# MLP up-projections by seven products of 2x2 blocks (Strassen's algorithm), sums of weight blocks on GpSimd, norm factor moved to the residual

## The chip, the cores and the metric

One core of a Trainium2 chip runs the whole program in one launch. The metric is the device time of one execution in microseconds, the median of several executions. The engines named below are PE (TensorE), DVE (VectorE), ACT (ScalarE), POOL (GpSimd) and SP (SyncE, which here only issues DMAs). All inputs and outputs are fp32.

## The reference

Two layers of a decoder trunk are applied to 512 prompt tokens and to 8 x 4 sample tokens that share all weights, so that every projection sees 544 tokens. Layer 0 mixes by sliding-window attention, layer 1 by a short gated convolution, both beside a cross-attention into 256 memory tokens. Behind the mixer each layer has the MLP that this case is about:

```python
def _rms_norm(x, g):
    xf = x.astype(jnp.float32)
    y = xf * lax.rsqrt(jnp.mean(xf * xf, axis=-1, keepdims=True) + EPS) * g.astype(jnp.float32)
    return y.astype(x.dtype)
...
        x = x + o @ p["w_out"][i]
        hm = _rms_norm(x, p["norm_mlp"][i])
        x = x + jnp.square(jax.nn.relu(hm @ p["w_up"][i])) @ p["w_down"][i]
```

D_MODEL is 1024 and D_FF is 4096: `w_up[i]` is 1024 x 4096 and `w_down[i]` 4096 x 1024.

## The kernel before

Activations lie transposed in SBUF: features on the 128 partitions (KC = 8 chunks of 128), 544 tokens along the free axis. `X` is the residual stream. PSUM holds at most 512 fp32 columns in a bank, so a result of 544 tokens takes two banks of 272 (HALF) each; `zps[0]` and `zps[1]` are two such pairs and take turns.

A plain fp32 product is replaced by three products of a rounded type (float32r): each operand is split into a high part (a copy that rounds) and a low part (value minus high part), and hi·hi + lo·hi + hi·lo is accumulated. ACT makes the high parts (the helper `copy`, L972), DVE the low ones (L705 for weights, L745 and L825 for activations).

Weights come in duos of 256 output columns: SP loads 1 MB into `stage[:, d]` (d = 0 or 1; `weights`, L373), ACT copies it to `w_hi[:, d]` (`split_hi`), DVE subtracts into `w_lo[:, d]` (`split_lo`, L705) and by that frees the stage for the next load. Two duos make a quad q with panels p = 0 to 3. A panel (`panel`, L419) makes 128 output features for all tokens: 8 chunks k, 3 part products, 2 halves of the tokens, thus 48 matmuls of 128x272.

The MLP of a layer runs in four groups (GROUPS) of 1024 hidden features. A group has eight up panels and then eight down panels. Behind each up panel DVE computes max(z, 0) times the norm factor `rstd` (L836), ACT squares it (L1077) and copies the high part (L972), DVE subtracts the low part (`hidden_lo`, L825). Behind each down panel DVE adds the result to `X` (`residual`, L753). The norm factor is not known when the first up panel starts: POOL sums the squares of `X` during the out-projection, PE sums over partitions (`colsum`), ACT takes the root and DVE the reciprocal while the second panel runs. The groups of a layer are a hardware loop on PE, and on DVE and ACT the first and the last group stand outside it.

The order on every engine is that of the code; engines meet only at semaphores. The functions that the change touches, with the line numbers of the profile:

## Time and profile before

| what | value |
|---|---|
| median of 3 executions | 1240.2 us (1237.94 to 1240.45) |
| the profiled execution | 1238.45 us, its span 1236.7 us |
| PE busy (matmuls) | 1203.8 us, 97% of the span |
| DVE busy | 595.4 us, 48% |
| ACT busy | 396.8 us, 32% |
| POOL busy | 216.3 us, 17% |
| weight loads | 92 DMAs of 1 MB, 4.9 us each to landing |

The busy times are shares of the whole span and mix stages with different limits; those of the MLP stages stand in the rows below. Instructions that PE runs one behind another overlap, so that the mean duration of a matmul is longer than the distance from one to the next.

### The profile page before, as it was taken

Reading aid. Unit: us, or ns where it says so; the run is one execution under the profiler, and the core shown is the slowest. Engines: PE = TensorE matmul, PEld = TensorE weight load, DVE = VectorE, ACT = ScalarE, POOL = GpSimd, SP = SyncE. Lnnn points to the kernel's source line nnn. Section 1 sums busy time; section 2 is a strip of 40 time slices with the busy share of each in tenths; the row PEclk is TensorE's granted clock in tenths of the full one; section 3 lists DMA queues with packets and bytes.
Section 4 is the critical chain, followed back from the end, with each engine's and each line's share of the span. In section 5 each row is a group of like instructions: output and inputs, shape, how many; then the busy total and the mean of one; then the engine's idle time right before and its main releaser. Section 6 shows DMA issues by size and latency. Waiting matters only on the chain.

```text
span 1236.7 us, 21836 instructions
## 1 busy us (share of the span) xinstructions
PE 1203.8 (97%) x9436; PEld 1164.1 (94%) x9436; DVE 595.4 (48%) x749; ACT 396.8 (32%) x578; POOL 216.3 (17%) x198
## 2 busy tenths in 40 slices
PE   4899899999999999999999999999999999999998
PEld 4899656999999999999999999999999999999998
DVE  7899765454333423424456645655342432333331
ACT  7332676324213213313332223323321421321320
POOL 7736644330000000000041212242000000000000
PEclk9999889999999999999999999999999999999999
DMA  7433431322222222221222322221222222122221
GB/s 276 164 107 114 140 116 56 137 103 68 103 75 97 97 75 92 77 102 68 102 75 96 137 69 69 70 103 68 103 79 93 75 98 102 68 102 77 93 95 45
DMA packets 22853, 120.16 MB, mean 97 GB/s; under 512 B 2676, under 2 KB 6644, under 8 KB 9732
## 3 DMA queue, kind: packets, MB, share of 16 engines
q1 hardware_dynamic: 17892, 100.93, 23.5%
q0 software_dynamic: 1632, 10.54, 2.3%
q10 hardware_dynamic: 3264, 7.74, 1.8%
q8 instruction: 50, 0.82, 0.3%
q14 instruction: 15, 0.12, 0.0%
HBM read 111.29 MB, written 5.69 MB: 95 GB/s over the span
## 4 chain that ended last, share of the span: by engine, by line
PE 87%; DVE 8%; POOL 1%; DMA 1%; issue 1%; ACT 1%; ACTq 0%; DVEq 0%; POOLq 0%
PE zps L419 80%; DVE tmp L730 2%; DVE w_lo L705 2%; PE tps L528 2%; PE ops L556 1%; PE ops L588 1%; PE zps L483 1%; DVE act_lo L858 1%; POOL sm L1246 1%; DVE act_lo L745 1%; DMA tmp<-z 1%; DVE z L715 0%; PE ops L572 0%; DVE rstd L722 0%; DVE sm L777 0%
## 5 line engine op out<-in xcount | busy, mean ns | idle before, releaser
L419 PE MATMUL zps<-act_hi,w_hi 128*128 128x272 f32 (+1 forms) x2880 | 608.0, 290 | 2.5 <-DVE w_lo L870 2.2
L419 PE MATMUL zps<-act_hi,w_lo 128*128 128x272 f32 (+1 forms) x2880 | 601.9, 289 | 0.0
L419 PE MATMUL zps<-act_lo,w_hi 128*128 128x272 f32 (+1 forms) x2880 | 600.2, 288 | 0.0
L419 PEld LDWEIGHTS zps<-act_hi,w_hi 128*128 128x128 f32 x2880 | 457.0, 189 | 7.5 <-DVE w_lo L870 2.9
L419 PEld LDWEIGHTS zps<-act_lo,w_hi 128*128 128x128 f32 x2880 | 456.3, 189 | 0.1
L419 PEld LDWEIGHTS zps<-act_hi,w_lo 128*128 128x128 f32 x2880 | 453.3, 189 | 0.0
L705 DVE TENSOR_TENSOR w_lo<-w_stage,w_hi 128x2048 fp32r<-128x2048 f32 x91 | 216.6, 2380 | 127.4 <-ACT w_hi L972 127.3
L972 ACT ACTIVATE w_hi<-w_stage 128x2048 fp32r<-128x2048 f32 (+1 forms) x93 | 175.5, 1888 | 277.1 <-PE zps L419 249.4
L753 DVE TENSOR_TENSOR x_res<-zps,x_res 128x544 f32<-128x544 f32 x80 | 57.9, 724 | 227.1 <-PE zps L419 226.3
L1077 ACT ACTIVATE tmp<-tmp 128x544 f32<-128x544 f32 x64 | 42.3, 661 | 246.9 <-DVE tmp L836 246.9
L836 DVE SCALAR_TENSOR_TENSOR tmp<-zps,rstd 128x544 f32<-128x544 f32 x64 | 46.2, 722 | 152.4 <-PE zps L419 152.4
L1246 POOL TENSOR_SCALAR sm<-sm,st 128x256 f32<-128x256 f32 (+2 forms) x55 | 54.5, 1003 | 117.1 <-DVE st L784 117.0
L1221 POOL TENSOR_TENSOR pacc<-x_res 128x544 f32<-128x544 f32 x4 | 4.9, 1214 | 363.4 <-DVE x_res L753 363.4
L972 ACT ACTIVATE act_hi<-x_res,con 128x544 fp32r<-128x544 f32 x32 | 23.9, 747 | 103.3 <-DVE x_res L753 103.3
L730 DVE RECIPROCAL tmp<-tmp 128x544 f32<-128x544 f32 (+1 forms) x16 | 49.5, 3097 | 8.0 <-ACT tmp L989 8.0
L1015 ACT ACTIVATE sm<-sm,st 128x257 f32<-128x257 f32 (+3 forms) x88 | 42.0, 480 | 29.4 <-DVE st L777 29.3
L1224 POOL TENSOR_TENSOR pacc<-pacc,psq 128x544 f32<-128x544 f32 x28 | 50.2, 1793 | 2.2
L825 DVE TENSOR_TENSOR act_lo<-tmp,act_hi 128x544 fp32r<-128x544 f32 x64 | 45.9, 717 | 6.3 <-ACT act_hi L972 6.3
L1223 POOL TENSOR_TENSOR psq<-x_res 128x544 f32<-128x544 f32 x28 | 33.8, 1208 | 69.8 <-DVE x_res L753 69.3
L972 ACT ACTIVATE act_hi<-tmp 128x544 fp32r<-128x544 f32 x64 | 42.2, 659 | 2.0
L745 DVE SCALAR_TENSOR_TENSOR act_lo<-x_res,con,act_hi 128x544 fp32r<-128x544 f32 x32 | 32.4, 1012 | 21.3 <-ACT act_hi L972 21.3
L972 ACT ACTIVATE pt<-tps 128x512 f32<-128x512 f32 (+1 forms) x41 | 22.4, 559 | 37.1 <-PE tps L528 37.0
(116 smaller groups left out, 530.2 us busy)
## 6 DMA issues: line engine op xcount, KB each, us to landing
w_stage<-wst SPq DMA_DIRECT2D x92, 1024.0 KB, 4.9
kx<-xkT POOLq DMA_DIRECT2D x4, 1024.0 KB, 5.3
vx<-xv POOLq DMA_DIRECT2D x4, 1024.0 KB, 7.0
x_res<-xT ACTq DMA_DIRECT2D x1, 2176.0 KB, 11.0
tmp<-z ACTq DMA_DIRECT2D x32, 68.0 KB, 2.0
yT<-x_res ACTq DMA_DIRECT2D x8, 272.0 KB, 2.0
memx<-memT SPq DMA_DIRECT2D x2, 512.0 KB, 4.7
vb<-swav POOLq DMA_DIRECT2D x1, 1024.0 KB, 7.5
```

Source lines behind the costliest of these rows:

```text
L419: mm = pe.matmul(zps[slot][:, h, 0:n], w_[:, d, k, w:w + 128], r_[:, k, c0 + h * n:c0 + (h + 1) * n], start=(j == 0 and i == 0), stop=(j = ...
L705: dve.tensor_tensor(w_lo[:, d], stage[:, d], w_hi[:, d].bitcast(f32), ALU.subtract).then_inc(w_los[d], 1)
L730: link(dve.reciprocal(tmp[:, 3, 0:cols], tmp[:, 2, 0:cols]))
L745: dve.scalar_tensor_tensor(out=lo[:, k, :], in0=X[:, k, :], scalar=gain(norm, k), in1=hi[:, k, :].bitcast(f32), op0=ALU.mult, op1=ALU.subt ...
L753: dve.tensor_tensor(halves(X[:, m, :]), zp(p % 2), halves(X[:, m, :]), ALU.add).then_inc(z_free[p % 2], 1)
L825: dve.tensor_tensor(lo[:, m, :], tmp[:, 3 + m % 2, :], hi[:, m, :].bitcast(f32), ALU.subtract).then_inc(u_lo, 1)
L836: dve.scalar_tensor_tensor(out=halves(tmp[:, m % 2, :]), in0=zp(m % 2), scalar=0.0, in1=halves(rstd[:, :]), op0=ALU.max, op1=ALU.mult).the ...
L972: return act.activation(out, in_, ACT.Copy, **kw)
L1015: ins = act.activation(sm[b][:, u, 0:w], sm[b][:, u, 0:w], ACT.Exp, bias=st[:, b, 0, u:u + 1], scale=-1.0, accum_out=st[:, b, 1, u:u + 1])
L1077: act.activation(tmp[:, 3 + m % 2, :], tmp[:, m % 2, :], ACT.Square).then_inc(u_sq, 1)
L1224: ins = pool.tensor_tensor(pacc[:, 0:cols], pacc[:, 0:cols], psq[:, 0:cols], ALU.add)
L1246: ins = pool.tensor_scalar(sm[at][:, u, 0:w], sm[at][:, u, 0:w], st[:, at, 2, u:u + 1], None, ALU.mult)
```

## The change

Only the up-projections, what prepares their operands and what takes their results are written anew; the down-projections and everything outside of the MLPs and the out-projections ahead of them stay.

- A duo (1024 inputs, 256 outputs) is seen as a 2x2 block matrix: two halves of 128 outputs by even and odd input chunks. The activations are a 2x2 block matrix too: even and odd chunks by the two halves of 272 tokens. In the variant of Strassen's algorithm with shared sums, seven products of such blocks take the place of eight. A product (`product`) is 4 chunks by 3 part products, thus 12 matmuls of 128x272 into one bank.
- The weight forms are A11, A12, A22 of the duo and four sums S1 to S4, made by POOL (`sums_12`, `sums_34`: four additions of 128x512 a duo into `wsum`). ACT and DVE split forms in place of whole duos (`hi_s12`, `hi_s34`, `hi_a11`, `hi_a12_a22` and the same with `lo_`). The forms lie where `w_hi` and `w_lo` lie.
- The activation forms (B11, D5, D6, T4, B21, B22, D7) are made once a layer, during the out-projection (`raw_even`, `raw_odd`, `form_hi`, `form_lo`), without the norm factor.
- The results of a duo are put together from products in PSUM and copies of partial sums: ACT copies t1, u2 and u5 out of PSUM, DVE adds (`take_c11`, `take_c12`, `take_c22`). One of the four result blocks stays in PSUM and is read by ACT (`relu_21`).
- relu and square are applied to unscaled values. The factor, now 1/(mean square + eps), is multiplied in at each down panel (`scaled_residual`), so that the residual there takes two DVE instructions in place of one.
- POOL loads the keys of the second layer's cross-attention (`kxs`) behind the first MLP in place of ahead of it, since the activation forms lie there.

The core of the diff (line numbers are not those of the profile):

```diff
+        W_A11, W_S1, W_S2, W_A12, W_A22, W_S3, W_S4 = 0, 1, 2, 4, 5, 6, 7
+        X_D5, X_D7, X_B21, X_B22, X_D6, X_T4, X_B11 = range(7)
+        PRODUCTS = {1: (W_A11, X_B11), 2: (W_A12, X_B21), 3: (W_S4, X_B22), 4: (W_A22, X_T4), 5: (W_S1, X_D5),
+                    6: (W_S2, X_D6), 7: (W_S3, X_D7)}
+        X_STEP = {1: 1, 5: 2, 6: 3, 2: 4, 3: 4, 7: 5, 4: 3}
...
+            def product(i, bank, l, begin, fresh, done):
+                fw, fx = PRODUCTS[i]
+                for a in range(KC // 2):
+                    if fresh:
+                        pe.wait_ge(x_los, 20 * l + 5 * a + X_STEP[i])
+                    for j, (pw, px) in enumerate(((0, 0), (0, 1), (1, 0))):
+                        mm = pe.matmul(bank, wf_hl[pw][:, fw, a, :], x_form(l, px, fx, a)[:, 0, :], start=(begin and a == 0 and j == 0),
+                                       stop=(a == KC // 2 - 1 and j == 2), skip_group_check=True)
+                mm.then_inc(done, 1)
...
+            def product_6(l, u, n, fresh):
+                pe.wait_ge(t1_out, u + 1)
+                product(6, bank_b(n), l, False, fresh, prod[6])
...
+            def product_7(l, u, n, fresh):
+                pe.wait_ge(w_lo_s34, u + 1)
+                pe.wait_ge(u2_out, u + 1)
+                product(7, bank_b(n), l, False, fresh, prod[7])
+            def product_3(l, u, n, fresh):
+                pe.wait_ge(u5_out, u + 1)
+                product(3, bank_c(n), l, False, fresh, z_full[0])
+            def product_4(l, u, n, fresh):
+                pe.wait_ge(c22_out, u + 1)
+                product(4, bank_b(n), l, False, fresh, z_full[1])
+            def mlp_group(q, l, u0, early=False, fresh=False, stat=None):
+                product_1(q, l, u0, 0, fresh)
+                for n in range(4):
+                    u, new = u0 + n, fresh and n == 0
+                    product_5(q, l, u, n, new)
+                    product_6(l, u, n, new)
+                    if n < 3:
+                        product_1(q, l, u + 1, n + 1, False)
+                        product_7(l, u, n, new)
+                        product_2(q, l, u, n, new, early)
+                    else:
+                        product_2(q, l, u, n, new, early)
+                        product_7(l, u, n, new)
+                    product_3(l, u, n, new)
+                    product_4(l, u, n, new)
+                if stat:
+                    colsum(stat, NT)
                 for m in range(8):
-                    panel(q + m // 4, m % 4, *act_hl[1 - l], ready=first if m == 0 else None)
-                    if m == 0 and stat:
-                        colsum(stat, NT)
-                for m in range(8):
-                    panel(q + (2 + m // 4), m % 4, *act_hl[l], ready=(lambda k: (u_lo, u0 + (k + 1))) if m == 0 else None)
-
...
+            def raw_odd(l, norm, a):
+                x0, x1, g0, g1 = X[:, 2 * a, :], X[:, 2 * a + 1, :], gain(norm, 2 * a), gain(norm, 2 * a + 1)
+                dve.scalar_tensor_tensor(out=x_tmp(a, T_D7), in0=x1[:, HALF:NT], scalar=g1, in1=x_tmp(a, T_Y),
+                                         op0=ALU.mult, op1=ALU.subtract).then_inc(x_raw, 1)
+                dve.wait_ge(x_raw, 16 * l + 4 * a + 2)
+                link(dve.scalar_tensor_tensor(out=x_tmp(a, T_D6), in0=x0[:, 0:HALF], scalar=g0, in1=x_tmp(a, T_D7),
+                                              op0=ALU.mult, op1=ALU.add))
+                dve.scalar_tensor_tensor(out=x_tmp(a, T_T4), in0=x1[:, 0:HALF], scalar=g1, in1=x_tmp(a, T_D6),
+                                         op0=ALU.mult, op1=ALU.subtract).then_inc(x_raw, 2)
...
+            def take_c11(u, n):
+                dve.wait_ge(t1_out, u + 1)
+                dve.wait_ge(prod[2], u + 1)
+                dve.tensor_tensor(half_tmp(0, 0), bank_a(n), t1_buf(n), ALU.add).then_inc(c11_out, 1)
+            def take_c12(q, u, n):
+                dve.wait_ge(u2_out, u + 1)
+                dve.wait_ge(z_full[0], q * 2 + (n + 1))
+                dve.tensor_tensor(half_tmp(0, 1), bank_c(n), u2_buf(n), ALU.add).then_inc(z_free[0], 1)
+            def take_c22(u, n):
+                dve.wait_ge(u5_out, u + 1)
+                dve.wait_ge(prod[7], u + 1)
+                dve.tensor_tensor(c22_buf, bank_b(n), u5_buf, ALU.add).then_inc(c22_out, 1)
+                dve.wait_ge(c22_out, u + 1)
+                dve.scalar_tensor_tensor(out=half_tmp(4, 1), in0=c22_buf, scalar=0.0, in1=c22_buf, op0=ALU.min,
+                                         op1=ALU.mult).then_inc(h2_out, 1)
...
+            def mlp_group(q, l, u0, y0, stat=None, then=None, more=True):
+                for n in range(4):
+                    u = u0 + n
+                    lo_s34(u)
+                    lo_a12_a22(q, n)
+                    if n == 0:
+                        lo_a11(u + 1, 1)
+                    else:
+                        hidden_lo(l, u0 * 2 + 2 * (n - 1), 2 * (n - 1))
+                    if n < 3:
+                        lo_s12(u + 1)
+                    else:
+                        split_lo(q + 2, 0)
+                    if n:
+                        hidden_lo(l, u0 * 2 + 2 * (n - 1) + 1, 2 * (n - 1) + 1)
+                    take_c22(u, n)
+                    take_c11(u, n)
+                    if n < 2:
+                        lo_a11(u + 2, n + 2)
+                    take_c12(q, u, n)
+                for i in range(2):
+                    hidden_lo(l, u0 * 2 + 6 + i, 6 + i)
...
+                    p = scaled_residual(q + 2, m)
+                    dve.wait_ge(y_mul, y0 + (m + 1))
+                    dve.tensor_tensor(X[:, m, :], tmp[:, 0, :], X[:, m, :], ALU.add).then_inc(z_free[p % 2], 1)
+                    dve.wait_ge(z_free[p % 2], (q + (2 + m // 4)) * 2 + (p // 2 + 1))
...
+            def hi_a11(q, u, n):
+                act.wait_ge(w_in[n % 2], (q + n // 2) * 16 + 16)
+                if n == 0:
+                    act.wait_ge(z_full[1], q * 2 - 1)
+                else:
+                    act.wait_ge(prod[1], u)
+                copy(w_form(0, W_A11)[:, 0], w_block(n % 2, 0, 0)).then_inc(w_hi_a11, 1)
+            def hi_a12_a22(q, u, n):
+                d = n % 2
+                act.wait_ge(w_sum34, u + 1)
+                act.wait_ge(w_in[d], (q + n // 2) * 16 + 16)
+                act.wait_ge(z_full[1], q * 2 + n)
+                src = stage[:, d].rearrange("p (a b) (f n) -> p b f a n", b=2, f=2)[:, 1]
+                copy(w_form(0, W_A12, 2), src).then_inc(w_his[d], 1)
...
+            def mlp_group(q, l, u0, early=False, then=None, last=False, more=True):
+                for n in range(4):
+                    u = u0 + n
+                    if n == 0:
+                        copy_t1(u, 0, early)
+                    hi_s34(q, u, n)
+                    if n:
+                        squared_1(q, u - 1, u0 * 2 + 2 * (n - 1), n - 1, early)
+                        relu_21(q, u0 * 2 + 2 * (n - 1), n - 1, early)
+                    hi_a12_a22(q, u, n)
+                    if n == 0:
+                        hi_a11(q, u + 1, 1)
+                    else:
+                        hidden_1_hi(l, u - 1, n - 1)
+                    copy_u5(u, n, early)
+                    copy_u2(q, u, n)
+                    if n < 3:
+                        hi_s12(q, u + 1, n + 1)
+                    else:
+                        act.wait_ge(w_in[0], (q + 2) * 16 + 16)
+                        act.wait_ge(prod[6], u + 1)
+                        copy(w_hi[:, 0], stage[:, 0]).then_inc(w_his[0], 1)
+                    if n:
+                        square_21(q, u - 1, n - 1)
+                        hidden_2_hi(q, l, u - 1, n - 1)
+                    if n < 3:
+                        copy_t1(u + 1, n + 1, early)
+                    if n < 2:
+                        hi_a11(q, u + 2, n + 2)
+                squared_1(q, u0 + 3, u0 * 2 + 6, 3, early)
+                relu_21(q, u0 * 2 + 6, 3, early)
+                hidden_1_hi(l, u0 + 3, 3)
+                square_21(q, u0 + 3, 3)
+                hidden_2_hi(q, l, u0 + 3, 3)
...
+            def sums_12(q, u, n):
+                d = n % 2
+                pool.wait_ge(w_in[d], (q + n // 2) * 16 + 16)
+                if not isinstance(u, int) or u > 0:
+                    pool.wait_ge(w_lo_s12, u)
+                pool.tensor_tensor(wsum[:, 0], w_block(d, 1, 0), w_block(d, 1, 1), ALU.add).then_inc(w_sum1, 1)
+                pool.wait_ge(w_sum1, u + 1)
+                pool.tensor_tensor(wsum[:, 1], wsum[:, 0], w_block(d, 0, 0), ALU.add).then_inc(w_sum12, 1)
+            def sums_34(q, u, n):
+                d = n % 2
+                if not isinstance(u, int) or u > 0:
+                    pool.wait_ge(w_lo_s34, u)
+                pool.tensor_tensor(wsum[:, 2], w_block(d, 0, 0), w_block(d, 1, 0), ALU.add)
+                pool.wait_ge(w_sum12, u + 1)
+                pool.tensor_tensor(wsum[:, 3], wsum[:, 1], w_block(d, 0, 1), ALU.add).then_inc(w_sum34, 1)
```

In the ACT fences below, `act_hi`, `w_hi` and `wf_64` are high parts of activations, of plain weights and of weight forms, `w_sum` the sums of POOL. In the DVE fences `act_lo`, `w_lo` and `wf_65` are the low parts. `zps` and `ops` are PSUM.

ACT at the start of a group of layer 0, before: the high part of a whole duo, then square and high part of the first panels.

```order
L972 ACTIVATE w_hi<-w_stage 128x2048
L1077 ACTIVATE tmp<-tmp 128x544
L972 ACTIVATE act_hi<-tmp 128x544
L1077 ACTIVATE tmp<-tmp 128x544
L972 ACTIVATE act_hi<-tmp 128x544
```

ACT at the same place now, from the copy t1 of the first product on.

```order
L1212 ACTIVATE tmp<-zps 128x272
L1212 ACTIVATE wf_64<-w_sum 128x1024
L1212 ACTIVATE wf_64<-w_stage 128x1024
L1212 ACTIVATE wf_64<-w_stage 128x512
L1212 ACTIVATE tmp<-zps 128x272 x2
L1212 ACTIVATE wf_64<-w_sum 128x1024
```

The high part of A11 of the second duo (128x512) now stands behind the t1 copy and two copies of 128x1024; before, one copy of 128x2048 served two panels.

DVE during one duo in the middle of the up-projection (two panels), before.

```order
L705 TENSOR_TENSOR w_lo<-w_stage,w_hi 128x2048
L836 SCALAR_TENSOR_TENSOR tmp<-zps,rstd 128x544
L825 TENSOR_TENSOR act_lo<-tmp,act_hi 128x544
L836 SCALAR_TENSOR_TENSOR tmp<-zps,rstd 128x544
L825 TENSOR_TENSOR act_lo<-tmp,act_hi 128x544
```

DVE during one duo now (the second of a group, n = 1).

```order
L841 TENSOR_TENSOR wf_65<-w_sum,wf_64 128x1024
L852 TENSOR_TENSOR wf_65<-w_stage,wf_64 128x1024
L1019 TENSOR_TENSOR act_lo<-tmp,act_hi 128x544
L837 TENSOR_TENSOR wf_65<-w_sum,wf_64 128x1024
L1019 TENSOR_TENSOR act_lo<-tmp,act_hi 128x544
L1035 TENSOR_TENSOR tmp<-zps,tmp 128x272
L1037 SCALAR_TENSOR_TENSOR tmp<-tmp 128x272
L1025 TENSOR_TENSOR tmp<-ops,tmp 128x272
L845 TENSOR_TENSOR wf_65<-w_stage,wf_64 128x512
L1030 TENSOR_TENSOR tmp<-zps,tmp 128x272
```

Five instructions have become ten; seven of them read both operands from SBUF, before three did.

POOL during one duo now; before it had no instruction there.

```order
L1593 TENSOR_TENSOR w_sum<-w_stage 128x512
L1595 TENSOR_TENSOR w_sum<-w_sum,w_stage 128x512
L1601 TENSOR_TENSOR w_sum<-w_stage 128x512
L1603 TENSOR_TENSOR w_sum<-w_sum,w_stage 128x512
```

The four additions stand behind the waits for the load of the duo and for the low parts of the duo ahead.

## Rows read from the trace of the kernel before

**Rows 1.** Page, part 1: busy time, share of the span and instructions
```profile
PE 1203.8 (97%) x9436; PEld 1164.1 (94%) x9436; DVE 595.4 (48%) x749; ACT 396.8 (32%) x578; POOL 216.3 (17%) x198
```
**Rows 2.** Chain that ended last, pieces in order: start us, us, what
```profile
274.32 384.86 PE zps L419 x3072
...
854.57 378.85 PE zps L419 x3024
1233.45 0.72 DVE x_res L753
```
**Rows 3.** One group of layer 0: busy PE, PEld, DVE, ACT, POOL, clock, DMA
```profile
371.00:467.00 96.00, 96.00 (x769) 96.00 (x768) 34.52 (x33) 25.44 (x24) 0.00 (x0) 1.00 0.26 88
```
**Rows 4.** Timeline, mem panels of 256 columns: start us, us, engine line op
```profile
44.39 0.28 PE L419 MATMUL zps<-act_lo,w_hi 128*128 128x256 f32 x1
...
46.98 0.28 PE L419 MATMUL zps<-act_hi,w_lo 128*128 128x256 f32 x1
```
**Rows 5.** Groups by form: xcount | busy, mean ns | idle before, releaser
```profile
L705 DVE TENSOR_TENSOR w_lo<-w_stage,w_hi 128x2048 fp32r<-128x2048 f32 x91 | 216.6, 2380 | 127.4 <-ACT w_hi L972 127.3
L836 DVE SCALAR_TENSOR_TENSOR tmp<-zps,rstd 128x544 f32<-128x544 f32 x64 | 46.2, 722 | 152.4 <-PE zps L419 152.4
L1077 ACT ACTIVATE tmp<-tmp 128x544 f32<-128x544 f32 x64 | 42.3, 661 | 246.9 <-DVE tmp L836 246.9
L717 DVE TENSOR_TENSOR tmp<-zps,rstd 128x256 f32<-128x256 f32 x8 | 3.3, 414 | 0.0
L972 ACT ACTIVATE pt<-tps 128x256 f32<-128x256 f32 x6 | 2.2, 375 | 2.5 <-PE tps L528 2.5
L972 ACT ACTIVATE w_hi<-w_stage 128x1024 fp32r<-128x1024 f32 x2 | 2.0, 1039 | 0.0
```
**Rows 6.** Timeline, DVE and POOL beside each other at the program's start
```profile
7.04 1.89 POOL L1261 TENSOR_TENSOR msq<-memx 128x1024 f32<-128x1024 f32 x1
9.01 2.41 POOL L1263 TENSOR_TENSOR msq<-msq 128x1024 f32<-128x1024 f32 x1
9.14 2.57 DVE L858 SCALAR_TENSOR_TENSOR act_lo<-memx,con,act_hi 128x256 fp32r<-128x256 f32 x1
...
11.50 1.33 POOL L1263 TENSOR_TENSOR msq<-msq 128x512 f32<-128x512 f32 x1
...
15.96 1.21 DVE L870 TENSOR_TENSOR w_lo<-w_stage,w_hi 128x1024 fp32r<-128x1024 f32 x1
```
**Rows 7.** Timeline, a weight split of DVE beside POOL, and DVE reading PSUM
```profile
29.66 3.17 DVE L705 TENSOR_TENSOR w_lo<-w_stage,w_hi 128x2048 fp32r<-128x2048 f32 x1
30.77 3.28 POOL L1224 TENSOR_TENSOR pacc<-pacc,psq 128x544 f32<-128x544 f32 x1
...
32.77 0.41 DVE L717 TENSOR_TENSOR tmp<-zps,rstd 128x256 f32<-128x256 f32 x1
```
**Rows 8.** Timeline, end of a down panel: who starts behind whom
```profile
364.11 0.41 PE L419 MATMUL zps<-act_hi,w_lo 128*128 128x272 f32 x2
364.36 0.41 PE L419 MATMUL zps<-act_hi,w_hi 128*128 128x272 f32 x2
364.56 1.92 ACT L972 ACTIVATE w_hi<-w_stage 128x2048 fp32r<-128x2048 f32 x1 [10.05 <-PE zps L419]
366.51 2.29 DVE L705 TENSOR_TENSOR w_lo<-w_stage,w_hi 128x2048 fp32r<-128x2048 f32 x1 [1.22 <-ACT w_hi L972]
368.97 0.33 SPq L373 DMA_DIRECT2D w_stage<-wst  x1
```
**Rows 9.** Loads of weights during the first MLP, from issue
```profile
DMA to landing us min/median/max: 4.8/4.9/6.4
```
**Rows 10.** PE's longest idle time ahead of a restart in the memory panels
```profile
39.31 0.66 PE L454 MATMUL ops<-con,tmp 128*128 128x128 f32 x2 [2.78 <-DVE memv L739]
```
**Rows 11.** PE in two single microseconds behind it: busy (x), clock
```profile
41.00:42.00 1.00, 1.00 (x7) 0.50 0.00 0
45.00:46.00 1.00, 1.00 (x11) 1.00 1.02 434
```

320 lines of the change are left out of this document (258 added, 62 removed).

## The prediction, written before the changed kernel ran

> **What bounds the kernel now.** I read the page's busy times first, then the chain of waits, then one group in windows. PE is busy for 97% of the span [rows 1]. The chain shows why: from 274.3 us on it is one piece of 3072 matmuls on PE in 384.86 us, and the same in the second MLP with 3024 in 378.85 us; behind the last one comes a single DVE instruction [rows 2]. That is 125.3 ns from one 128x272 matmul to the next, without a gap. In one group (96 us) PE has no idle time, DVE works 34.5 us, ACT 25.4 us and POOL nothing [rows 3]. So matmuls taken out of the MLPs come off the time one for one, as long as DVE, ACT and POOL keep PE fed.
>
> **What is removed.** A duo of the up-projection costs 96 matmuls before and 7 x 12 = 84 now. There are 4 duos a group, 4 groups, 2 layers, thus 32 duos and 384 matmuls fewer: 384 x 0.1253 = 48.1 us. A product takes 12 x 0.1253 = 1.50 us, the seven of a duo 10.5 us where two panels took 12.0. A product now writes one bank 12 times running, where a panel alternated between two. The memory panels did that already: 22 steps from 44.39 to 46.98 us, 118 ns each for 256 columns [rows 4], so I take no loss for it.
>
> **What is added, duo by duo.** Durations: DVE 0.72 us for 544 columns, 0.41 for 256 out of PSUM [rows 5], 1.21 for 1024 [rows 6]; on that line 0.69 for 512 and 0.43 for 272. ACT 1.04 for 1024, 0.66 for 544, 0.375 for 256 [rows 5]; so 0.63 for 512 and 0.39 for 272. POOL 1.33 for 512 [rows 6].
> ACT per duo: three forms of 1024, four of 544, five of 272, one of 512 = 3.1 + 2.6 + 2.0 + 0.6 = 8.3 us. DVE: 3 x 1.21 + 2 x 0.72 + 0.69 + 4 x 0.43 = 7.5 us. POOL: 4 x 1.33 = 5.3 us. Each alone is under 10.5 us, but three things couple them.
>
> First, DVE and POOL don't run beside each other when DVE reads two operands from SBUF. A DVE instruction of 256 elements issued at 9.14 us took 2.57 us and ended at 11.71, 0.29 behind the POOL addition that ended at 11.42; the next POOL addition, issued at 11.50, ended at 12.83, 1.12 us behind that DVE instruction [rows 6]. At 30.77 us a POOL addition took 3.28 us beside a DVE split that ended at 32.83, but a DVE instruction reading PSUM went through in 0.41 us while POOL ran [rows 7]. So there is one path that one of them holds for a whole instruction, and who waits gets it next. A DVE instruction holds it for its duration less 0.13 us (0.29 of the 0.41 us of 256 columns), POOL for 1.12 of 1.33. Per duo DVE holds it 3 x 1.07 + 0.53 + 2 x 0.57 + 0.28 = 5.2 us and POOL 4 x 1.12 = 4.5: 9.7 of 10.5 us. The Trainium skill (SBUF — State Buffer, section "SBUF: two separate sides") calls this an exclusive lock for the whole instruction, between GpSimd and a DVE instruction with two SBUF inputs, and no sharing of bandwidth. By proportional sharing instead, no one would queue behind a whole instruction and the sum below would be about 20 us lower, the second case. The trace agrees with the lock, by the 2.57 us.
>
> Second, the load that refills a weight stage is issued 0.17 us behind the split that frees it [rows 8] and lands 4.9 us later [rows 9]. Third, a result is seen 0.2 us behind the start of PE's next matmul, and ACT to DVE takes 0.03 us [rows 8]; instructions queued on one engine start 0.1 us before the one ahead ends.
>
> **The start of a group.** Count from the start of product 1 of the first duo. ACT copies t1 at 1.7 to 2.1, then the high parts of S3/S4 (to 3.1), A12/A22 (4.0) and A11 of the second duo (4.6). DVE makes the low parts of S3/S4 by 4.3 and of A12/A22 by 5.4. POOL's third addition has waited for the path since 4.6 and holds it to 6.6, so that the low part of A11 ends at 7.1. PE has done products 1, 5 and 6 at 4.5 and now needs it: 2.6 us idle. Bounds: 1.5 us if DVE goes first, 3.7 us if two additions come between.
>
> **The middle duos.** The chain is: DVE's last result of duo n-1 (c12) at x, counted from product 5 of duo n; ACT relu, square, relu of the block in PSUM, A12/A22, a high part, u5 and u2 end at x + 3.85; product 7 wants u2 at 4.5. So PE waits if x is over 0.65. Laid out with the path, x is -0.4, +0.4 and -0.8 for n = 1, 2, 3: no stall, but 0.25 us from one. For n = 2 it is the reload that makes x late: stage free at 3.5, filled at 8.6, high part 9.25, POOL's addition ahead of DVE to 10.0, low part 10.6, c12 10.9.
>
> **The last duo of a group.** There product 2 comes third and wants the low parts of A12/A22 at 3.0; they end at 3.5, 0.56 us lost. DVE then has the split of the first down duo, 2.29 us alone [rows 8], ahead of c22, which product 4 waits for: 8.75 against 8.1, 0.70 us. Together 1.3 us. The hidden values and the second down duo come in time (low part of chunk 6 is needed 4.5 us into panel 0 and made at 3.7). One group: 42.1 + 2.6 + 1.3 = 46.0 us where 48.1 stood.
>
> **The start of a layer's MLP.** With chunk 7 of the residual come three DVE instructions, three high and three low parts; ACT gets to t1 at 5.5 (1.7 in other groups). Product 6 starts at 5.9, A11's low part is ready at 10.9: 6.4 us idle instead of 2.6, thus 3.8 more, twice. Bounds 2 and 6 each.
>
> **The rest.** PE's clock: after 2.78 us idle at 39.3 us [rows 10] the granted clock was 0.50, that is 1.2 GHz, and 7 matmuls started in a microsecond instead of 11 [rows 11], 4 x 0.118 = 0.5 us lost per microsecond. It was full again by 45 us, so a drop costs between 0.5 and 2.5 us; I take 1.2. The stalls above are as long. I take 4 us for 3 or 4 drops in 10 stalls, between 0 and 12. The end: the last residual takes two instructions of 0.72 us, +0.75. In the down panels DVE has 2 x 0.72 a panel of 6.0 us, hidden by it. The root on ACT goes, the reciprocal moves into the first down panels with a margin of 2 us. The keys that load later are needed 24 us after.
>
> **The sum**, against the profiled execution of 1238.45 us (its median is 1240.2, 1.75 more): -48.1 + 8 x 2.6 (20.8) + 8 x 1.3 (10.4) + 2 x 3.8 (7.6) + 4 + 0.75 = -4.6 us, thus 1233.9, and 1236 on the scale of the median. Nine tenths of what the arithmetic saves go back in waits.
>
> **Rivals.**
> *A clear gain (30%).* DVE gets the path first at the group starts and no clock falls: 8 x 1.5 = 12 for the starts, 2 x 2 for the layers, 0.7 x 8 = 6 at the last duos, 0.75: -25 us, 1215 us. For it: DVE's next instruction is issued before the one ahead ends. Against it: POOL's addition issued at 9.01 us had the path ahead of the DVE instruction issued at 9.14 [rows 6], and here POOL waits first.
> *The middle duos stall (26%, slower).* Place: product 7 of duos 1 to 3 waiting for u2; it decides from x over 0.65. With POOL additions of 1.8 us, as they would be if each waited 0.5 us for the path, the path is held or waited for 9.7 + 2 = 11.7 us a duo, 1.2 us over PE's 10.5. On 24 duos (n = 1 to 3) 29 us, less the margin of 0.25 each: +23 us, 1259 us.
> *Waits cost sequencer time (6%, slower).* ACT waits for two or three semaphores ahead of most instructions, in the loop against registers. On ACT's 13 instructions a duo with 0.1 us each it is 9.6 of 10.5 us, and the chain to u2 0.5 us longer: about 0.3 us on 24 duos, 1243 us. Against it: the groups in the hardware loop kept PE as busy as any, 96.0 of 96 us [rows 3].
> *PE is slower in a product (3%, slower).* If it went as 150 ns instead of 125, 2688 matmuls would cost 67 us and the time be 1303. Rows 4 speak against it.
>
> **Chances.** The forecast case has 35%, with its own range 1226 to 1246; the time predicted is 1236. Differences under 0.2% (2.5 us) can't be told from none here. Of the forecast case 19 points of the 35 are faster by more than that, 10 within it, 6 slower. Faster is then 0.30 + 0.19 = 0.49, the same 0.10, slower 0.26 + 0.06 + 0.03 + 0.06 = 0.41. The range for 8 in 10 is 1213 to 1262 us, which holds the other cases but the slowest and the better end of the first.
>
> **What would show it.** PE's matmuls 384 fewer; in each group an idle time of PE of about 2.6 us ahead of the second product 1, released by DVE's low part of A11 (in the first group of a layer more); DVE splits and POOL additions longer than 1.21 and 1.33 us by each other; product 7 of the middle duos without a wait. Wrong would be: product 7 waiting for ACT's u2 in every duo, POOL not overlapping with DVE longer than alone, or PE idle under 1 us at the group starts.

## The result and the profile after

The changed kernel takes 1264.4 us (median of 4 executions, 1258.7 to 1269.3) against 1240.3 us of the kernel before (1237.9 to 1241.5): a ratio of 1.0195, 95% interval 1.0146 to 1.0244. It is 24 us slower. The prediction said 1236 us, in a range of 1213 to 1262; the time lies outside of it, and above the kernel before, where a time 4 us below it was forecast. The profiled execution took 1261.96 us, with a span of 1260.0.

The page of the kernel after, from its parts 1 (busy time, share, instructions), 2 (granted clock of TensorE in tenths, 40 slices) and 4 (the chain):

```profile
PE 1178.6 (94%) x9052; PEld 1131.2 (90%) x9052; DVE 830.7 (66%) x1039; ACT 501.2 (40%) x855; POOL 416.8 (33%) x326
...
PEclk9999899978999999999999999997999999999999
...
PE 69%; DVE 17%; issue 4%; ACT 4%; POOL 3%; DMA 1%; ACTq 0%; DVEq 0%; POOLq 0%; SPq 0%
```

Against [rows 1] PE has 384 matmuls fewer, as said, and works 25 us less (1203.8 before), where 48 us of matmuls went: much of the rest is matmuls that now run at the lower clock, as shown below. DVE went from 595.4 to 830.7 us and POOL from 216.3 to 416.8. The chain, nearly all PE before [rows 2], now goes through DVE for 17%.

**Where in the program.** The instruction that adds a chunk to the residual is a clock for both kernels: it stands once behind every panel of an out-projection or a down-projection. DVE's timeline of the kernel before, the first layer (start us, us, engine, line, operation): first and last chunk of the out-projection, last of the first down-projection, last of the layer.

```profile
225.33 0.72 DVE L753 TENSOR_TENSOR x_res<-zps,x_res 128x544 f32<-128x544 f32 x1 [1.41 <-PE zps L419]
...
267.43 0.72 DVE L753 TENSOR_TENSOR x_res<-zps,x_res 128x544 f32<-128x544 f32 x1 [3.47 <-PE zps L419]
...
364.56 0.73 DVE L753 TENSOR_TENSOR x_res<-zps,x_res 128x544 f32<-128x544 f32 x1 [5.29 <-PE zps L419]
...
653.20 0.72 DVE L753 TENSOR_TENSOR x_res<-zps,x_res 128x544 f32<-128x544 f32 x1 [3.47 <-PE zps L419]
```

The same four of the kernel after (in the down-projections it is the second of two instructions now):

```profile
222.00 0.73 DVE L896 TENSOR_TENSOR x_res<-zps,x_res 128x544 f32<-128x544 f32 x1 [1.40 <-PE zps L478]
...
272.07 0.71 DVE L896 TENSOR_TENSOR x_res<-zps,x_res 128x544 f32<-128x544 f32 x1
...
376.28 0.72 DVE L1082 TENSOR_TENSOR x_res<-tmp,x_res 128x544 f32<-128x544 f32 x1
...
663.53 0.72 DVE L1082 TENSOR_TENSOR x_res<-tmp,x_res 128x544 f32<-128x544 f32 x1
```

Their differences, for both layers, beside the change that the prediction's terms give for the same stretch (us; the clock's 4 us and the end's 0.75 had no place in it). Since the stamp in a down-projection is now the second of two instructions, about 0.75 us of the change to the end of group 0 is the stamp and not a delay of PE:

| stretch | before | after, layer 0 / 1 | change | predicted change |
|---|---|---|---|---|
| out-projection, chunk 0 to 7 | 42.1 / 40.6 | 50.1 / 48.7 | +8.0 / +8.1 | 0 |
| to the end of group 0 | 97.1 | 104.2 / 104.2 | +7.1 each | -6.0 + 2.6 + 1.3 + 3.8 = +1.7 |
| groups 1 to 3 | 288.6 | 287.3 / 286.6 | -1.4 / -2.0 | 3 x (-6.0 + 2.6 + 1.3) = -6.3 |
| a layer | 427.9 / 426.4 | 441.5 / 439.6 | +13.7 / +13.2 | -4.6 |

The two layers together went from 854.3 to 881.1 us. Below I call this sum the two layers' time. It is the better measure of an edit in it, since the program ahead of the first out-projection, nearly the same code in all kernels here, ended between 221 and 231 us from one profile to another.

**What stands there.** First the second half of an out-projection and the start of the MLP, in windows (stretch, us, busy us and count of PE, PEld, DVE, ACT, POOL, then the clock, share of the DMA engines, GB/s):

```profile
242.00:256.00 14.00, 13.41 (x108) 13.22 (x107) 11.98 (x15) 4.38 (x6) 5.44 (x4) 1.00 0.23 82
256.00:270.00 14.00, 10.25 (x80) 9.84 (x79) 12.78 (x13) 4.15 (x7) 9.17 (x7) 0.99 0.02 5
270.00:284.20 14.20, 6.85 (x27) 6.21 (x27) 13.03 (x13) 5.94 (x10) 9.80 (x8) 0.50 0.05 6
```

DVE is busy for 12 to 13 of 14 us in all three. PE's rows show when it starves, and that it isn't during the out-projection:

```profile
266.51 1.37 PE L678 MATMUL zps<-xf,wf 128*128 128x272 f32 x9 [1.63 <-DVE wf L845]
270.76 3.77 PE L678 MATMUL zps<-xf,wf 128*128 128x272 f32 x15 [2.88 <-DVE xf L993]
279.20 3.09 PE L678 MATMUL zps<-xf,wf 128*128 128x272 f32 x12 [4.67 <-ACT tmp L1212]
284.21 5.81 PE L678 MATMUL zps<-xf,wf 128*128 128x272 f32 x24 [1.93 <-DVE wf L845]
```

PE ended the eighth panel at 264.9 us, with one wait of 0.59 us on the way. DVE added that panel to the residual only at 272.07, 7.2 us later; in the kernel before it came within 0.2 us of the panel's end. So the +8.0 us of the table is a backlog of DVE. PE pays for it behind its last panel, with four waits of 11.1 us in all, and in the waits it falls to the lower clock (0.50, 1.2 GHz, from 270.7 to about 290 us). The 15, 12 and 24 matmuls at that clock, and the 12 behind them (1.93 us), take about 6 us longer than such groups take at full clock in v5a (3.2 us for 24, 1.75 for 12), by my estimate. The second layer shows the same rows within 0.1 us.

One pair of panels shows what DVE does. From DVE's and POOL's timelines:

```profile
238.96 1.21 DVE L971 SCALAR_TENSOR_TENSOR tmp<-x_res,con,tmp 128x272 f32<-128x272 f32 x1
240.09 1.60 DVE L993 SCALAR_TENSOR_TENSOR xf<-x_res,con,xf 128x272 fp32r<-128x272 f32 x1
...
242.71 0.50 DVE L976 SCALAR_TENSOR_TENSOR tmp<-x_res,con,tmp 128x272 f32<-128x272 f32 x1
243.25 1.22 DVE L979 SCALAR_TENSOR_TENSOR tmp<-x_res,con,tmp 128x272 f32<-128x272 f32 x1
244.57 1.42 DVE L981 SCALAR_TENSOR_TENSOR tmp<-x_res,con,tmp 128x272 f32<-128x272 f32 x1
...
238.67 1.21 POOL L1634 TENSOR_TENSOR psq<-x_res 128x544 f32<-128x544 f32 x1 [6.92 <-DVE x_res L896]
239.95 1.44 POOL L1635 TENSOR_TENSOR pacc<-pacc,psq 128x544 f32<-128x544 f32 x1
242.82 1.35 POOL L1634 TENSOR_TENSOR psq<-x_res 128x544 f32<-128x544 f32 x1 [1.43 <-DVE x_res L896]
244.25 1.44 POOL L1635 TENSOR_TENSOR pacc<-pacc,psq 128x544 f32<-128x544 f32 x1
```

Three DVE instructions of 272 columns that make the sums of hidden blocks have one size and form. The first, 0.11 us ahead of POOL, takes 0.50 us; the next takes 1.22 and ends at 244.47, 0.30 us behind POOL's end at 244.17; the third ends at 245.99, again 0.30 behind POOL's second. POOL's two instructions are the squares of the residual that it made before, too:

```profile
238.23 1.09 POOL L1223 TENSOR_TENSOR psq<-x_res 128x544 f32<-128x544 f32 x1 [3.10 <-DVE x_res L753]
239.40 1.71 POOL L1224 TENSOR_TENSOR pacc<-pacc,psq 128x544 f32<-128x544 f32 x1
```

They cost PE nothing there, for DVE had, beside the weight splits, only a residual of 0.72 us and a low part of 0.93 a chunk. Now DVE's instructions wait for them, and all stand in one chain: residual, sums, ACT's forms, DVE's low parts, the weight split, next residual. A pair of panels takes DVE 13.94 us (residuals at 237.81 and 251.75) where PE needs 12.0. The first pair of this layer took 15.8 us (12.0 before), the third 13.94 again.

Then a group's start, group 1 of the first layer, from the timelines of the four engines:

```profile
375.25 4.70 PE L678 MATMUL zps<-xf,wf 128*128 128x272 f32 x36
382.43 1.96 PE L678 MATMUL zps<-xf,wf 128*128 128x272 f32 x7 [2.48 <-DVE wf L845]
...
376.96 0.40 ACT L1212 ACTIVATE tmp<-zps 128x272 f32<-128x272 f32 x1 [11.89 <-PE zps L678]
377.25 1.05 ACT L1212 ACTIVATE wf<-w_sum 128x1024 fp32r<-128x1024 f32 x1
378.20 1.57 ACT L1212 ACTIVATE wf<-w_stage 128x1024 fp32r<-128x1024 f32 x2
...
379.48 1.22 DVE L852 TENSOR_TENSOR wf<-w_stage,wf 128x1024 fp32r<-128x1024 f32 x1
380.62 1.76 DVE L845 TENSOR_TENSOR wf<-w_stage,wf 128x512 fp32r<-128x512 f32 x1
...
379.64 2.18 POOL L1601 TENSOR_TENSOR w_sum<-w_stage 128x512 f32<-128x512 f32 x1 [10.30 <-DVE wf L841]
```

This is what the prediction drew: products 1, 5 and 6, then a wait for the low part of A11 (L845), which stands behind two larger splits and behind POOL's addition (1.76 us, not 0.69). What the wait does to the clock behind it, in windows of PE:

```profile
379.80:382.43 2.63, 0.15 (x2) 1.00 0.27 34
382.43:385.00 2.57, 2.57 (x11) 0.51 0.89 360
390.00:400.00 10.00, 10.00 (x82) 1.00 0.31 107
```

At full clock 82 matmuls start in 10 us; behind the wait 11 start in 2.57 us.

### The profile page after: what moved, and what is told of

It is laid out like the page before. It is cut to its first block, busy times and chain, and to the rows that moved or that the text cites. A ratio compares the mean times of both kernels' runs of the same rounds, so it can differ in the third digit from the quotient of the medians.

```text
span 1260.0 us, 22251 instructions
## 1 busy us (share of the span) xinstructions
PE 1178.6 (94%) x9052; PEld 1131.2 (90%) x9052; DVE 830.7 (66%) x1039; ACT 501.2 (40%) x855; POOL 416.8 (33%) x326
## 4 chain that ended last, share of the span: by engine, by line
PE 69%; DVE 17%; issue 4%; ACT 4%; POOL 3%; DMA 1%; ACTq 0%; DVEq 0%; POOLq 0%; SPq 0%
PE zps L478 42%; PE zps L678 17%; PE ops L678 3%; DVE w_lo L829 2%; DVE tmp L873 2%; ACT wf L1212 1%; PE tps L587 1%; POOL sm L1657 1%; DVE wf L852 1%; ACT w_hi L1212 1%; DVE wf L845 1%; PE ops L615 1%; PE ops L647 1%; DVE x_res L896 1%; PE zps L542 1%
## 5 line engine op out<-in xcount | busy, mean ns | idle before, releaser
L478 PE MATMUL zps<-act_hi,w_hi 128*128 128x272 f32 (+1 forms) x1856 | 395.3, 291 | 3.7 <-DVE w_lo L1110 2.2
L478 PE MATMUL zps<-act_hi,w_lo 128*128 128x272 f32 (+1 forms) x1856 | 389.2, 288 | 0.0
L478 PE MATMUL zps<-act_lo,w_hi 128*128 128x272 f32 (+1 forms) x1856 | 388.3, 288 | 0.0
L678 PE MATMUL zps<-xf,wf 128*128 128x272 f32 x2304 | 318.3, 299 | 42.4 <-DVE wf L845 22.2
L678 PEld LDWEIGHTS zps<-xf,wf 128*128 128x128 f32 x2304 | 308.7, 197 | 48.0 <-DVE wf L845 24.5
L478 PEld LDWEIGHTS zps<-act_hi,w_hi 128*128 128x128 f32 x1856 | 295.0, 189 | 9.1 <-DVE w_lo L1110 2.9
L478 PEld LDWEIGHTS zps<-act_lo,w_hi 128*128 128x128 f32 x1856 | 294.4, 189 | 0.1
L478 PEld LDWEIGHTS zps<-act_hi,w_lo 128*128 128x128 f32 x1856 | 292.6, 189 | 0.0
L829 DVE TENSOR_TENSOR w_lo<-w_stage,w_hi 128x2048 fp32r<-128x2048 f32 x59 | 146.6, 2484 | 44.8 <-ACT w_hi L1212 44.2
L1593 POOL TENSOR_TENSOR w_sum<-w_stage 128x512 f32<-128x512 f32 x32 | 43.5, 1359 | 345.8 <-DMA w_stage<-wst 278.2
L1212 ACT ACTIVATE wf<-w_sum 128x1024 fp32r<-128x1024 f32 x64 | 67.7, 1057 | 114.8 <-PE zps L478 60.4
L1601 POOL TENSOR_TENSOR w_sum<-w_stage 128x512 f32<-128x512 f32 x32 | 49.2, 1537 | 108.9 <-DVE wf L841 108.7
L852 DVE TENSOR_TENSOR wf<-w_stage,wf 128x1024 fp32r<-128x1024 f32 x32 | 42.5, 1327 | 26.5 <-ACT wf L1212 26.5
## 6 DMA issues: line engine op xcount, KB each, us to landing
x_res<-xT ACTq DMA_DIRECT2D x1, 2176.0 KB, 10.8
```

Source lines behind the costliest of these rows:

```text
L478: mm = pe.matmul(zps[slot][:, h, 0:n], w_[:, d, k, w:w + 128], r_[:, k, c0 + h * n:c0 + (h + 1) * n], start=(j == 0 and i == 0), stop=(j = ...
L678: mm = pe.matmul(bank, wf_hl[pw][:, fw, a, :], x_form(l, px, fx, a)[:, 0, :], start=(begin and a == 0 and j == 0), stop=(a == KC // 2 - 1 ...
L829: dve.tensor_tensor(w_lo[:, d], stage[:, d], w_hi[:, d].bitcast(f32), ALU.subtract).then_inc(w_los[d], 1)
L852: dve.tensor_tensor(w_form(1, W_A12, 2), src, w_form(0, W_A12, 2).bitcast(f32), ALU.subtract).then_inc(w_los[d], 1)
L1212: return act.activation(out, in_, ACT.Copy, **kw)
L1593: pool.tensor_tensor(wsum[:, 0], w_block(d, 1, 0), w_block(d, 1, 1), ALU.add).then_inc(w_sum1, 1)
```

## The experiments

Three theories are told apart by the first four runs: the order of the preparing work at a group's start; POOL beside DVE, in the out-projection by squares and in the MLP by weight sums; the clock that falls in the waits.

**e1_start: the order of a group's start**

```
 ACT, n == 0:   copy_t1(u, 0, early)
+               hi_a11(q, u + 1, 1)
                hi_s34(q, u, n)
                hi_a12_a22(q, u, n)
-               hi_a11(q, u + 1, 1)
 DVE, n == 0:
+               lo_a11(u + 1, 1)
                lo_s34(u)
                lo_a12_a22(q, n)
-               lo_a11(u + 1, 1)
```

> Only the order of a group's first steps changes: the high and low parts of block A11 of the second duo are made right behind the copy of product 1 (ScalarE: copy, A11, S3/S4, A12/A22; VectorE: A11, S3/S4, A12/A22). Theory that the order of the preparing work sets the time (each group's product 1 of the second duo waits 2.6 us for A11's low part, and TensorE's clock then runs at half in 4 of 6 looped groups): the wait goes to under 0.3 us in all 8 groups, 8 x 2.5 = 20 us, and the slow stretches behind it with it, about 5 us more: 1264 becomes 1236 to 1244. Rival that the waits merely move (A12/A22 or S3/S4 then come late for product 2 or 7 of the same duo): under 6 us gained. Rival that the out-projection and the layer's start hold all the loss: unchanged there, so at most the 20 us above and never more.

Measured: 1250.9 us (1249.5 to 1251.5), ratio to the kernel before 1.0084 (1.0058 to 1.0110): 13.4 us less than the kernel after. The two layers took 863.3 us, 17.8 less, of which 3.6 in each first group. PE's timeline shows groups 1 to 3 starting with 60 matmuls and no wait:

```profile
379.01 7.73 PE L678 MATMUL zps<-xf,wf 128*128 128x272 f32 x60
```

From the last residual of one group to the first down residual of the next it took 52.1 to 52.3 us in five of six groups (53.5 in the sixth). After, it was 53.1 to 53.2 in the three groups where the clock held (the expectation said two), and 54.7 to 55.8 in the three where it fell. So the gain is 1 us a group in the first kind, 2.3 to 2.7 in the second. In the first kind that is less than the 2.5 us of the wait: other waits, hidden behind it till now, show up. Product 7 waits 0.4 us for ACT, and so on (16 waits for the ACT copies instead of 3). The expected 1236 to 1244 was too good.

**e2_nosq: POOL's squares cut**

```
-                    x = src[:, k, 0:cols]
+                    cols = 8 if n in (3, 5) and k else whole
+                    x = src[:, k, 0:cols]
```

> GpSimd's squares of the residual in the two out-projections are cut to 8 columns for seven of the eight chunks (the norm factor is then wrong; nothing else is left out), so GpSimd's two-input additions of 544 columns are gone there. Theory that VectorE's raw sums are held up by GpSimd on the way to SBUF that the two share (0.50 against 1.2 to 1.4 us): the pair of panels goes from 13.94 to about 12.1 to 12.6 us, layer starts 6 to 10 us less each, together -12 to -20 us, and L976, L979, L981 fall under 0.8 us. Rival that the sequence of VectorE and ScalarE (residual, forms, split, in one chain) is what takes 13.9 us: under 4 us in all.

Measured: 1242.9 us (1237.9 to 1247.7), ratio 1.0025 (1.0005 to 1.0045): 21.4 us less. The two layers: 856.3 us, 24.8 less. The chunks of the out-projections take 42.5 and 41.4 us again (50.1 and 48.7 after). DVE's timeline:

```profile
244.82 0.50 DVE L976 SCALAR_TENSOR_TENSOR tmp<-x_res,con,tmp 128x272 f32<-128x272 f32 x1
245.36 0.50 DVE L979 SCALAR_TENSOR_TENSOR tmp<-x_res,con,tmp 128x272 f32<-128x272 f32 x1
245.97 0.50 DVE L981 SCALAR_TENSOR_TENSOR tmp<-x_res,con,tmp 128x272 f32<-128x272 f32 x1
```

The three sums take 0.50 us each, and the second pair of panels 12.0 us (residuals at 240.21 and 252.23); the first, where chunk 0 is still squared whole, takes 14.2. The eighth residual stands 0.6 us behind the start of product 1, and no longer 5.6. The chain of DVE and ACT fits beside PE by itself; the rival that it is the chain falls.

**e3_nosum: POOL's weight sums cut**

```
-    pool.tensor_tensor(wsum[:, 0], w_block(d, 1, 0), w_block(d, 1, 1), ALU.add)
+    pool.tensor_tensor(part(wsum[:, 0], few), part(w_block(d, 1, 0), few), part(w_block(d, 1, 1), few), ALU.add)
     (and so the other three; part(ap, True) is ap[:, 0:1, 0:8])
```

> GpSimd's four additions of weight blocks are cut to 8 columns for every duo but the first of each layer (the weights' sums are then wrong; nothing else is left out). Theory that the sums on GpSimd are hidden beside TensorE but lengthen VectorE's work in the groups: groups 1 to 3 lose little, 0 to 1 us each, and the layer start 1 to 2 us: -2 to -10 us in all. Rival that contention with GpSimd's sums is the bulk of the 24 us lost: -15 us or more. Rival that they cost nothing: within 1.5 us of 1264.

Measured: 1249.0 us (1246.5 to 1252.1), ratio 1.0075 (1.0050 to 1.0099): 15.4 us less; the two layers 864.0, 17.1 less. More than I gave it. The groups 1 to 3 take 52.0 to 52.3 us, as in e1_start. The wait for A11 is shorter (longest 1.7 us instead of 2.5), and the granted clock behind it is 1.00 in all six. So e1_start and e3_nosum take largely the same microseconds in groups 1 to 3, from two sides.

**e4_warm: dummy matmuls in the wait**

```
+                    if n == 0:
+                        for j in range(5):
+                            pe.matmul(tps[:, 0, 0:HALF], ones, con[:, C_IDENT:C_IDENT + HALF], start=True, stop=True)
                     if n < 3:
                         product_1(q, l, u + 1, n + 1, False)
```

> Five matmuls on constants (272 columns of plain fp32, about 0.45 us each) into a free PSUM bank stand between product 6 of the first duo and product 1 of the second in every group, so that TensorE works through most of the 2.6 us wait; results are unchanged. Rival theory that the clock falling after the waits is a main part of the loss: the clock stays at full speed behind group starts (x48 matmuls in 7.6 us become 5.8), 8 groups x 1.5 = -8 to -12 us, if the dummies take no longer than the wait. Theory that the waits themselves are the loss: -4 to -7 us, since only 4 to 5 of 8 groups show the half clock. If the dummies overrun the wait: +0.3 us a group, so at worst +3.

Measured: 1260.1 us (1258.8 to 1260.8), ratio 1.0159 (1.0133 to 1.0185): 4.2 us less; the two layers 872.8, 8.4 less, 5.8 of them in groups 1 to 3. Every one of groups 1 to 3 now takes 53.1 to 53.3 us, which is what the groups without a fallen clock took before this edit (53.1 to 53.2; the others 54.7 to 55.8). The clock costs 1.5 to 2.7 us where it falls. By the median this run takes back a sixth of the loss, by the two layers' time a third. At a layer's start it can't show the clock's share: the 15 and 12 matmuls ahead of the dummies still run at the lower clock (3.77 and 3.09 us), the wait of 4.7 us for ACT's copy of t1 is still there, and the dummies, slow themselves, fill the 1.9 us wait behind it and 2 us more.

**e5_late: the squares moved into the first group**

```
 POOL, a layer's start:
+    sums_12(duo 0), sums_34(duo 0)
+    wait until the last form of the hidden input is made
     for n in 1, 2, 3:
         sums_12(duo n), sums_34(duo n)
+        squares of 3, 3 or 2 chunks
```

> GpSimd's squares of both out-projections stand behind the weight sums of duos 1 to 3 of a layer's first group (3, 3 and 2 chunks), and the sums of duo 0 stand ahead of everything; those of duo 1 wait until the last form of the hidden input is made. All is computed. Theory that GpSimd's additions beside VectorE's raw sums hold the out-projection: the pairs of panels go to 12.0 us as without squares, -21 us as with the squares left out, of which up to 5 come back in the first groups where the squares now run: 1243 to 1250. Rival that the cost only moves with the squares (the first group loses what the out-projection gains): over 1255.

Measured: 1262.7 us (1259.8 to 1266.1), ratio 1.0175 (1.0152 to 1.0197), the same as the kernel after. The out-projections went to 42.1 and 40.6 us, as before the change; the stretch to the first down residual went from 65.0 to 71.8 and 70.8. The rival held: the cost moved with the squares.

**v3a: e1_start and e5_late together**

> The order of a group's start (A11 right behind the copy of product 1) and the late squares together. Theory that the two costs are apart from each other: 1264 - 13 - (14 to 21) = 1230 to 1237, below the 1240 of the kernel before. Rival that both took from the same wait at a layer's start: 1240 to 1248.

Measured: 1253.1 us (1250.7 to 1255.7), ratio 1.0098 (1.0074 to 1.0122), worse than both cases written down, and 2 us over e1_start. PE waited 21.6 us for c22 (L1035), at most 4.5 at once, about 17 of them in four waits of the two first groups. The reason is in POOL's and DVE's timelines:

```profile
289.47 1.95 POOL L1640 TENSOR_TENSOR psq<-x_res 128x544 f32<-128x544 f32 x1
291.50 2.22 POOL L1641 TENSOR_TENSOR pacc<-pacc,psq 128x544 f32<-128x544 f32 x1
293.79 1.65 POOL L1592 TENSOR_TENSOR w_sum<-w_stage 128x512 f32<-128x512 f32 x1
295.52 1.30 POOL L1594 TENSOR_TENSOR w_sum<-w_sum,w_stage 128x512 f32<-128x512 f32 x1
...
297.94 1.23 DVE L837 TENSOR_TENSOR wf<-w_sum,wf 128x1024 fp32r<-128x1024 f32 x1 [3.64 <-ACT wf L1212]
```

The sums of duo 2 start at 293.79 behind three chunks of squares. They end at 296.8; DVE, in order, sits 3.64 us ahead of the low parts, and c22 is queued behind them. That points to POOL's queue, which is worked in order, more than to the path; v4a tests it.

**v3b: c22 ahead of the split in the last duo**

```
 DVE, n == 3:
+                add_c22(u, n)
                 split_lo(q + 2, 0)
                 hidden_lo(...)
-                add_c22(u, n)
                 square_22(u)
```

> The kernel of v3a, and in the last duo of a group VectorE's sum C22 stands ahead of the split of the first down-projection duo (2.3 us), so that product 4 needn't wait for it (0.4 to 0.8 us in each of 8 groups). If that wait costs what it shows: 3 to 5 us under v3a. Rival that the split then comes late for the first down panel: within 1.5 us of v3a.

Measured: 1260.9 us (1260.3 to 1261.7), ratio 1.0170 (1.0153 to 1.0187): 7.9 us slower than v3a. PE's waits:

```profile
PE zps L678 <- DVE tmp L1035: 16.7, 4, 4.7
PE zps L478 <- DVE tmp L1030: 12.1, 8, 1.7
```

The waits for c22 in the last duos went (4.9 us less in eight), and eight new ones of 1.5 us came: the first down panel (L478) waits for the taking of c12 (L1030). It doesn't overwrite c12's bank; the guard counts one taking more than it needs. Product 4's wait had covered that, so neither the trace of after nor I had seen it.

**e6_all: e1_start, e2_nosq, e3_nosum and v3b's order together**

> Both orders of v3b, and GpSimd's squares and sums cut to 8 columns (norm factor and weight sums wrong, as in the two runs before). Theory that the whole loss is the group start, GpSimd beside VectorE, and the last duo, each once: 1264 - 13 - 21 - 15 - 4 = 1211, with up to 8 us less gained where two of them shortened the same wait: 1211 to 1219. Were the seven products themselves slower than the matmuls they replace, or the order inside a middle duo at fault, it would stay above 1225.

Measured: 1223.7 us (1221.8 to 1225.0), ratio 0.9868 (0.9848 to 0.9889). That is 40.7 us less than the kernel after; the two layers took 838.6 us, 42.5 less. The same 12.1 us of waits for c12 are in it:

```profile
PE zps L478 <- DVE tmp L1030: 12.1, 8, 1.7
```

So the run misses the expected 1211 to 1219 by 4.7 us and stays just under the 1225 of the rival. Taking the 12.1 us off would give about 1212, but no run shows that they would come off: v4b below removes the same waits and gains nothing. What the run shows is that group start, POOL beside DVE and the last duos together hold more than the 24 us of loss, and that no slower product is needed to explain it. They don't hold all that the change lost: 48.1 us of matmuls went, and this kernel, which leaves work out, is 16.6 us faster than the one before.

**v4a: another order on POOL in the first group**

```
+    sums_12(1), sums_34(1), sums_12(2), squares of chunk 0, sums_34(2),
+    sums_12(3), squares of chunk 1, sums_34(3), squares of chunks 2 to 7
     column sum behind the first down panel
```

> The kernel of v3a with another order on GpSimd in a layer's first group: the weight sums of duos 2 and 3 no longer wait behind squares (one chunk between them, the last six after the sums of duo 3), and the column sum of the squares stands behind the first down panel. Theory that v3a lost its gain to GpSimd's in-order queue (product 4 of duos 1 and 2 of the first groups waited 4.1 and 4.5 us for C22, which VectorE makes behind the low parts of late sums): these waits go under 1 us, 2 x 8 us and the clock behind them: 1253 becomes 1232 to 1240. Rival that it is the squares' holding VectorE up in the first group, whatever the order: over 1247.

Measured: 1241.3 us (1238.8 to 1245.6), ratio 1.0018 (1.0004 to 1.0033): 11.8 us under v3a, as the queue theory says, 1.3 us past the edge of the range. The longest wait for c22 is 1.4 us now, and the stretch to the first down residual 66.8 us instead of 70.9. The path still costs there: e1_start, with the squares in the out-projection, took 61.4 for this stretch, and v5a, without them on POOL, takes 60.4.

**v4b: v3b's order, and the guard one lower**

```
-                        pe.wait_ge(z_free[slot], q * 2 + p // 2)
+                        pe.wait_ge(z_free[slot], q * 2 + p // 2 - spare)     # spare = 1 in the first down panel
```

> v4a with the order of v3b for the last duo, and the first down panel no longer asks for the taking of the last C12, which it doesn't overwrite (v3b: 8 waits of 1.5 us for it, 12.1 us in all). If that guard was what made v3b 8 us slower than v3a: 3 to 6 us under v4a. Rival that the split or the hidden blocks then come late by as much: within 1.5 us of v4a.

Measured: 1242.7 us (1240.0 to 1245.5), ratio 1.0017 (1.0003 to 1.0031), no different from v4a. The waits for c12 are gone as expected, but nothing is gained. Groups 1 to 3 take 53.5 us to the first down residual (52.2 in v4a) and 40.0 from there on (41.5), which is 2.1 us less in the two layers. The two first groups take 4.2 us more: there the first down panel waits up to 2.6 us for the low part of a hidden block. So the rival held.

**v4c: relu of block 21 first on ACT**

> v4b with ScalarE's relu of block 21 ahead of the squaring of blocks 11 and 12, so that product 1 of the third duo needn't wait for its bank (0.5 us in each group of v3a): 2 to 4 us under v4b if nothing else ends the wait; rival that the hidden blocks made later cost as much: within 1.5 us of v4b.

Measured: 1247.4 us (1244.3 to 1250.1), ratio 1.0060 (1.0038 to 1.0081), 5 us slower than v4b. PE's waits for ACT's copies rose from 8.1 to 11.9 us and those for A12/A22 (L852 in after) from 6.8 to 10.4. Squaring block 11 and 12 earlier was worth more than the bank. Both cases written down were missed: the rival had the direction, but the cost was 5 us and not within 1.5.

**e7_onein: POOL's squares replaced by copies of the same size**

```
-    link(pool.tensor_tensor(psq[:, 0:cols], x, x, ALU.mult))
-    ins = pool.tensor_tensor(pacc[:, 0:cols], pacc[:, 0:cols], psq[:, 0:cols], ALU.add)
+    link(pool.tensor_scalar(psq[:, 0:cols], x, 1.0, None, ALU.mult))
+    ins = pool.tensor_scalar(pacc[:, 0:cols], psq[:, 0:cols], 1.0, None, ALU.mult)
```

> The kernel after the change, with GpSimd's squaring and adding in the out-projections replaced by copies of the same 544 columns (tensor_scalar, one input; the norm factor is wrong, nothing else is left out). Rival theory that only GpSimd instructions with two inputs hold VectorE up: the pairs of panels go from 13.9 to about 12.0 us as in e2_nosq, 1243. Theory that any GpSimd instruction that reads SBUF does, for its time: the pairs stay within 0.6 us of 13.9 and the time above 1256, less what the copies are shorter.

Measured: 1247.4 us (1243.4 to 1250.9), ratio 1.0055 (1.0031 to 1.0079), 17 us less than the kernel after. The out-projections took 43.2 and 42.0 us (50.1 and 48.7 after, 42.5 and 41.4 in e2_nosq): the rival held in the main, 4 us above its 1243. DVE's groups and two rows of POOL's timeline:

```profile
L971 DVE SCALAR_TENSOR_TENSOR tmp<-x_res,con,tmp 128x272 f32<-128x272 f32 x3 | 2.7, 907 | 0.1
L979 DVE SCALAR_TENSOR_TENSOR tmp<-x_res,con,tmp 128x272 f32<-128x272 f32 x3 | 2.3, 757 | 0.1
...
240.23 1.67 POOL L1635 TENSOR_SCALAR psq<-x_res 128x544 f32<-128x544 f32 x1 [4.94 <-DVE x_res L896]
241.98 1.65 POOL L1636 TENSOR_SCALAR pacc<-psq 128x544 f32<-128x544 f32 x1
```

In L971's group one of the three stands beside a squaring that was kept (1.21 us); the other two took 0.75 and 0.76. POOL is busy for longer with a copy (1.67 us) than with a squaring (1.21), yet DVE's instructions grow by 0.25 us (0.50 to 0.76), not by 0.72. So DVE doesn't wait for POOL's busy time as such. The run changes the number of inputs and the instruction (`tensor_scalar` in place of `tensor_tensor`) together; which of the two matters it doesn't show.

**v5a: the squares on ACT and PE**

```
+    ACT, out-projection: act.activation(sqr[:, k % 2, :], X[:, k, :], ACT.Square)      # fp32r
+    PE, three panels later: for h in range(2):
+        pe.matmul(tps[:, h, 0:HALF], ones_r, sqr[:, k % 2, half h], start=(k == 0), stop=(k == KC - 1))
     POOL: the weight sums of duo 0 first, no squares in the out-projections
     and the order of e1_start
```

> The order of a group's start mended, and the squares off GpSimd: ScalarE squares each chunk of the residual (rounded to fp32r), and TensorE adds the eight up in one PSUM bank by 16 matmuls on ones (about 0.12 us each, 2 us a layer). GpSimd keeps the weight sums, those of duo 0 ahead. If the three costs are what the single runs showed, a layer's pairs of panels take 12.0 us, the first group about 60 us to its first down residual (v4a 66.8): 1241 - 2 x 6 = 1226 to 1232, faster than the kernel before. Rival that ScalarE's squares (0.63 us each) push its forms and splits, which lie on the same chain: the pairs go over 12.6 us and the time to 1236 or more.

Measured: 1228.4 us (1224.1 to 1231.4), ratio to the kernel before 0.9907 (0.9885 to 0.9929). It computes all that the kernel before does, except that the squares under the norm factor are rounded to fp32r, and is faster than both kernels. The page and one of eight such rows a layer of PE's timeline:

```profile
PE 1169.7 (96%) x9076; PEld 1120.0 (92%) x9076; DVE 806.2 (66%) x1039; ACT 508.4 (42%) x872; POOL 384.6 (31%) x296
...
239.38 0.42 PE L672 MATMUL tps<-sqr,ones_r 128*128 128x272 f32 x2
```

The two layers take 844.1 us, 10.1 less than before the change: out-projections 43.3 and 41.9, the stretch to the first down residual 60.4 and 60.6, groups 52.0. The pairs of panels are not the even 12.0 us that was expected: they take 14.2, 14.4 and 9.3 us in the first layer. By their mean, 12.6, the rival's sign stood at its edge, but its cost did not come: the last residual is 1.2 us later than in the kernel before.

## Why the prediction was wrong

By its own steps, in the order of the text:

- **What is removed, -48.1 us: right.** 384 matmuls are gone. In a product 82 start in 10 us at full clock, 122 ns each, where that rival (3%) had 150.
- **POOL and DVE exclude each other: right as a mechanism.** L979 and L981 end 0.30 us behind POOL's instruction, as the 0.29 us of [rows 6]. The Trainium skill (SBUF — State Buffer, section "SBUF: two separate sides") has the pair held by whichever starts first, a GpSimd instruction or a DVE instruction with two SBUF inputs, for the whole instruction. With POOL's squares and sums the trace agrees. With POOL's one-input copies in e7_onein it doesn't, 0.25 us of wait beside 1.67 us of copy, and there the measurement decides.
- **The start of a group, 2.6 us: right.** Product 1 of the second duo was put 7.1 us behind the first product of the group; it started 7.2 us behind it (375.25 and 382.43), with 2.48 us of wait in that row, and 2.48 to 2.54 in the five others.
- **The last duo, 1.3 us: about right.** Waits of 0.34 for A12/A22 and 0.81 for c22 stood in group 1. Each row's wait counts from the end of the last matmul, which lies about 0.2 us behind the point where the next one would have started, so that the two cost about 1.5 us.
- **The middle duos hold: right.** In groups 1 to 3 of the first layer PE waited for nothing but what is named above; the rival (26%) that product 7 waits for u2 in each of them is not what made it slower.
- **The clock, 4 us, bounds 0 to 12: much too low.** In three of the six groups behind the first ones the clock fell, at 1.5 to 2.7 us each, not 1.2; e4_warm took back 5.8 us there. Behind each layer's start it was 0.50 for nearly 20 us, which cost about 6 us a layer by the estimate above. That makes about 18 us. The prediction took every drop for as short as the one in [rows 11]; at a layer's start PE waited again and again at the lower clock.
- **Groups 1 to 3, -2.1 us each.** They gained 0.5 us (first layer) and 0.7 us (second) on the mean: 1.5 to 1.6 where the clock held, and between a gain of 0.1 and a loss of 1.1 where it fell. That is 9.2 us of the miss in two layers, 5.8 by the clock and 3.4 by the rest.
- **The start of a layer's MLP, 2 x 3.8 us, bounds 2 to 6: this is the step that failed.** It counted from the last chunk on: three DVE instructions, three high and three low parts, with DVE free when that chunk comes. From there on the count was good: 4.67 + 1.93 us of idle time where it had 6.4. But all eight chunks of the out-projection bring such work, and there the step booked nothing. DVE was 7.2 us behind PE when chunk 7 came. The window of the out-projection had no count of what DVE then has beside each panel, and it stood in none of the rivals. I had costed "what the change adds duo by duo" and left out what it adds chunk by chunk: ten DVE instructions per pair of panels where two stood (five sums, five low parts), most with two SBUF inputs, on the path that POOL's squares use. The change had not touched the squares. Measured: +8.0 and +8.1 us in the out-projections (predicted 0), +7.1 instead of +1.7 from there to the end of group 0. That is 16.1 + 10.8 = 26.9 us. For PE it came as 11.7 us of idle time a layer instead of 6.4 and, with the waits, as the lower clock: the clock's 12 us at the layers' starts are in the 26.9.

Together: 26.9 + 9.2 us, less the 4.75 us of clock and end that the prediction booked apart, less 3.5 us by which the stages outside the two layers were shorter (attention -3.3, convolution -0.2): 28 us. From 1233.9 that is the 1262 of the profiled execution.

e2_nosq shows the share of the squares: 21 us by the median. e1_start's order gives 13 and e3_nosum's sums 15. They overlap, above all the last two; e6_all, with all of them and the order of the last duo, gives 41 and not 49.

The two levers of the change are sound, and v5a keeps both; what it lacked was room on one path. What stays open: what makes up the 3.4 us in groups 1 to 3 that are not the clock's; where the rest of the 48 us stays in e6_all; what the lower clock at a layer's start costs by itself, since no run holds the clock up there with the waits in place; and why the stage ahead of the first out-projection differs by up to 10 us between profiles of the same code.

## What to carry to other kernels

Work out the cost of a change at every place where its new instructions stand, not by the unit that it is sold by (here the duo). For the engines that it loads, compare each stage's work with the stage's time, old work included: two short DVE instructions a chunk with POOL beside them were harmless, a chain that fills the 12 us of two panels was not.

Work that hid for free on one engine can become the bound when its neighbour is loaded. Moving it in time may only move the cost (e5_late, v3a). Moving it to engines that don't share the path took it away (v5a). A wait that covers other waits shows the next one when it goes: where the clock holds, take a wait's length as the upper bound of what its removal gives (e1_start 1 us of 2.5 where the clock had held, 2.3 to 2.7 where it had fallen; v3b less than nothing).

An engine that falls behind needn't show as a wait at once. Here PE ran on for 42 us while DVE fell 7 us back, and the waits came a stage later. Ask how far each engine is behind at the end of a stage before you count the next one from zero.

## What the runs showed of the hardware

- A DVE instruction of 272 columns with two SBUF inputs takes 0.50 us alone, 1.2 to 1.6 beside POOL's `tensor_tensor` of 544 columns, and 0.76 beside POOL's one-input `tensor_scalar` of the same size, though that lasts longer (1.67 against 1.21 us). Who goes first isn't settled by a start a few hundredths ahead: with its start 0.11 us ahead of POOL's (242.71 and 242.82) the DVE instruction took 0.50 us, with 0.05 us (272.81 and 272.86) 1.43 us.
- After 2.5 us without a matmul PE's granted clock was 0.51 for the next 2.57 us in three of six groups (11 matmuls started), and 1.00 in the other three (20 matmuls) after a wait as long. With dummy matmuls in the wait it was 1.00 in all six, and so it was behind the shorter waits of e3_nosum (1.4 to 1.5 us).
- Adding eight chunks of squares over the partitions by 16 single-pass fp32r matmuls, a pair of which moves its neighbours 0.26 us apart (239.38 to 239.64 us in v5a), came out cheaper here than POOL's 15 instructions of 1.1 to 1.5 us, which keep DVE waiting.
